# Joining the token shift of a projection tile from its PSUM bank on VectorE

## The chip, the cores and the metric

The kernel runs on all 8 cores of one Trainium2 chip. Each core computes 256 of the 2048 positions; the time is that of the slowest core, in device microseconds, the median of the runs.

## The reference

One layer of a hybrid encoder: an input projection, a bidirectional RWKV-7 scan beside a short convolution, an output projection, and a feed-forward block. The part that matters here is the centred token shift of the projected columns:

```python
def _token_shift(p, mu):
    """Centred token shift on projected columns: p + mu * (0.5*(p[t-1]+p[t+1]) - p)."""
    zeros = jnp.zeros_like(p[:, :1])
    prev = jnp.concatenate([zeros, p[:, :-1]], axis=1)
    nxt = jnp.concatenate([p[:, 1:], zeros], axis=1)
    return p + mu * (0.5 * (prev + nxt) - p)

h = _rmsnorm(x, norm1_w[l]); p = h @ w_in[l]
ps, pc = p[..., :D_SHIFTED], p[..., D_SHIFTED:]
ps = _token_shift(ps, mu_shift[l])
r, k, v, xw, xa, xg = jnp.split(ps, split_pts, axis=-1)   # then the scan over positions
```

## The kernel before

Each core needs the scan's state at both ends of its own 256 positions, so it first runs the scan over the seven other (foreign) segments of 256 positions, in `phase_far`, and then its own segment in `phase_own`. `phase_far` has 14 steps `k` of 128 positions, two chunks `x` of 64 in each, and each step has six slots `l` in which one level of a triangular inverse is computed: `level_x` (TensorE, L998), X and its block-diagonal copy Xbd (VectorE, L782 and L776), `level_g` (TensorE, L1007 and L1009), and an eviction to GV (ScalarE). Beside these, the slots carry pieces of the step before (residual, correct, run_x, run_u, run_s), of the step after (decayed, raised, scores, turn), and, through `beside(slot)`, the preparation of a segment ahead of the scan.

That preparation is counted in slots `i` of a segment, 12 slots apart from segment to segment, with 18 slots (`AHEAD`) before the scan starts. Slot `i` of segment `s` holds the projection of tile `n = 9 s + i` for i = 0 to 8: one tile of `wa`, four of `k`, four of `v`; the eighth segment (the core's own) has four `r` tiles more. So there are 76 tiles. A tile is 24 matmuls of 258 columns (256 positions and one on either side) into one of two PSUM banks `proj[n % 2]`, 12 in `beside(slot, 0)` and 12 in `beside(slot, 1)`. ScalarE evicts tile i in slot i + 1, and VectorE shifts it in slot i + 2, in `shift`.

The order is written out by hand: each engine has one program, the loops over slots fix what comes after what, and semaphores tie the engines. TensorE's slot is `level_x`, one of residual, correct and run_s, `beside(slot, 0)`, `level_g`, one of run_x and run_u, turn or scores, `beside(slot, 1)`. ScalarE's slot begins with `beside(slot)`. VectorE's slot ends with it: `level`, residual, low_n, correct, run_s, decayed and raised, scores and high_n come first. The semaphore `raw_full` counts tiles that ScalarE has evicted whole, `raw_free` those whose neighbours VectorE has added, and `shifted` those whose shift VectorE has finished.

For each tile ScalarE writes `raw` (all 258 columns divided by the weight scale, L496) and `dst = (1 - mu) p` (the 256 middle columns, through the helper on L447). VectorE then adds the two neighbours from `raw` into `sides` (L642), and `dst += 0.5 mu sides` (L644).

Of the kernel before, what the change touches and what calls it, by code (L numbers as in the profile page):

```python
# [18 lines left out]
ALU = mybir.AluOpType  # L19
ACT = mybir.ActivationFunctionType  # L20

NCORES = 8
P = 128
# [3 lines left out]
OWN = S // NCORES  # L27
# [3 lines left out]
SEGW = OWN + 2  # L31
# [11 lines left out]
WS = 64.0  # L43
# [3 lines left out]
NPC = 11  # L47
MU_WA, MU_G0, MU_G1 = HP * NPC, HP * NPC + 1, HP * NPC + 2
NCOL = HP * NPC + 3
# [11 lines left out]
F_KK, F_V, F_CUM, F_KD, F_B = range(5)  # L61
NF = 5
O_KK, O_V, O_R, O_CUM, O_KD, O_B = 0, 1, 2, 3, 5, 7
# [3 lines left out]
def after(eng, sem, value):  # L67

    if value > 0:
        eng.wait_ge(sem, value)  # L70
# [188 lines left out]
class ScanBuffers:  # L259


    def __init__(self, sc, consts):
        def pair(name, shape, dt=F32):
            return [sc.sb(f"{name}{x}", shape, dt) for x in range(2)]

        def quad(name, shape, dt=F32):
            return [pair(f"{name}{q}_", shape, dt) for q in range(2)]

        self.chan, self.ones, self.ident = consts
        self.half, self.rest = (sc.sb(n, [P, NCOL]) for n in ("half", "rest"))  # L270
        self.halve = sc.sb("halve", [P, 1])
        self.identh = sc.sb("identh", [P, P], F16)
        self.idents = sc.sb("idents", [P, C], F16)
        self.E, self.Ei, self.kkr = pair("E", [P, HP, C + 1]), pair("Ei", [P, HP, C]), pair("kkr", [P, HP, C])
        self.bk = pair("bk", [P, 2, HP, 2, C])
        self.X, self.Xbd = pair("X", [P, HP, C], F16), pair("Xbd", [P, HP, P], F16)
        self.R, self.Rbd = pair("R", [P, HP, C], F16), pair("Rbd", [P, HP, P], F16)
        self.Vbd = pair("Vbd", [P, HP, P], F16)
        self.TI = pair("TI", [P, HP, P])

        self.BT, self.Z = quad("BT", [P, 2, HP, C]), quad("Z", [P, 2, HP, C])
        self.Nh, self.Nl = quad("Nh", [P, HP, P], F16), quad("Nl", [P, HP, P], F16)
        self.GV = quad("GV", [P, 2, HP, C], F16)
        self.lam = [pair(f"lam{n}_", [P, HP, 1]) for n in range(3)]


def phase_far(nc, d, b, hT, far_t, own_t, rooms, wst, w_in, state, finished):
# [13 lines left out]
    NR = 3  # L301
    with ExitStack() as stack:
        sc = Scope(nc, stack, "far")
# [5 lines left out]
            return [pair(f"{name}{q}_", shape, dt) for q in range(2)]  # L309


        chan, half, rest, ones, halve = b.chan, b.half, b.rest, b.ones, b.halve
        idn, idh, ids = b.ident, b.identh, b.idents
        E, Ei, kkr, bk = b.E, b.Ei, b.kkr, b.bk
        X, Xbd, R, Rbd, Vbd, TI = b.X, b.Xbd, b.R, b.Rbd, b.Vbd, b.TI
# [6 lines left out]
        raw = [sc.sb(f"raw{n}", [P, SEGW]) for n in range(NR)]  # L322
        sides, wa = sc.sb("sides", [P, OWN]), sc.sb("wa", [P, OWN])
        xwa_hi, xwa_lo = sc.sb("xwa_hi", [P, OWN], F16), sc.sb("xwa_lo", [P, OWN], F16)
        K = sc.sb("K", [P, HP, OWN])
# [8 lines left out]
        proj = [sc.ps(f"proj{n}") for n in range(2)]  # L334
# [26 lines left out]
        factors_done = sc.sem("factors_done")  # L361
        block = stack.enter_context(nc.Block())

        def dest(a, one):

            if one < FAR:
                return far_t[one % 2][:, a, :, :]
            return own_t[:, {F_KK: O_KK, F_V: O_V, F_CUM: O_CUM, F_KD: O_KD, F_B: O_B}[a] + (one - FAR), :, :]
# [74 lines left out]
        def _(act):  # L443
            own = Chain(act, act_own)

            def copy(dst, src, sem, scale=1.0):
                nc.scalar.activation(dst, src, ACT.Copy, scale=scale).then_inc(sem, 1)  # L447
# [38 lines left out]
            def piece(s, i):  # L486
                if i == NORM_AT and s + 1 < NSET:
                    split_lora(s + 1)
                if s == FAR and R_AT - 2 <= i < R_AT - 2 + HP:
                    split_r(i - R_AT + 2)  # L490
                if 1 <= i <= NS or R_AT < i <= R_AT + HP:
                    j = i - 1 if i <= NS else NS + i - 1 - R_AT
                    n = NS * s + j
                    act.wait_ge(proj_done, n + 1)
                    after(act, raw_free, n - NR + 1)
                    nc.scalar.activation(raw[n % NR][:, :], proj[n % 2][:, 0:SEGW], ACT.Copy, scale=1 / WS)  # L496
                    name, h = (SHARED + EXTRA)[j]
                    if name == "wa":
                        after(act, xwa_lo_done, s)
                        dst, mu = wa[:, :], MU_WA  # L500
                    elif name == "k":
                        after(act, k_used, s)
                        dst, mu = K[:, h, :], h * NPC + MU_K
                    elif name == "r":
                        dst, mu = own_t[:, O_R, h, :], h * NPC + MU_R
                    else:
                        dst, mu = dest(F_V, s)[:, h, :], h * NPC + MU_V
                    copy(dst, proj[n % 2][:, 1:OWN + 1], raw_full, rest[:, mu:mu + 1])
                if i == 3:
                    act.wait_ge(shifted, NS * s + 1)  # L510
                    own.link(nc.scalar.activation(wa[0:64, :], wa[0:64, :], ACT.Tanh))
                    copy(xwa_hi[:, :], wa[:, :], xwa_hi_done)
                if 4 <= i < 4 + HP:
                    h = i - 4
                    act.wait_ge(shifted, NS * s + h + 2)
                    nc.scalar.activation(norm_of(s)[:, h, :], K[:, h, :], ACT.Square,
                                         scale=chan[:, h * NPC + K_K:h * NPC + K_K + 1]).then_inc(sq_done, 1)
                if LORA_AT < i <= LORA_AT + HP:
                    rates(s, i - LORA_AT - 1)
                if i == LORA_AT + HP + 1:  # L520
                    mixed_rates(s)
                if i == LORA_AT + HP + 2:
                    decay_logits(s)
                if i == NORM_AT + 3:

                    act.wait_ge(floored, 2 * s + 2)
                    sq = norm_of(s)
                    own.link(nc.scalar.activation(sq, sq, ACT.Ln))
                    nc.scalar.activation(sq, sq, ACT.Exp, scale=-0.5).then_inc(unit_done, 1)
                if s == FAR and BACK_AT < i <= BACK_AT + HP:  # L530
                    rates(FAR + 1, i - BACK_AT - 1)
                if s == FAR and i == BACK_AT + HP + 1:
                    decay_logits(FAR + 1)
                    mixed_rates(FAR + 1)
# [58 lines left out]
            for j in range(W_AHEAD):  # L593
                split_w(j)
            split_lora(0)
            act.wait_ge(factors_done, 4)
            for slot in range(AHEAD):
                if slot + W_AHEAD < NS:
                    split_w(slot + W_AHEAD)
# [29 lines left out]
        def _(dve):  # L629
# [7 lines left out]
            def shift(n, dst, mu):  # L637

                r = raw[n % NR]
                dve.wait_ge(raw_full, n + 1)  # L640
                after(dve, shifted, n)
                nc.vector.tensor_tensor(sides[:, :], r[:, 0:OWN], r[:, 2:SEGW], ALU.add).then_inc(raw_free, 1)  # L642
                dve.wait_ge(raw_free, n + 1)
                nc.vector.scalar_tensor_tensor(out=dst, in0=sides[:, :], scalar=half[:, mu:mu + 1], in1=dst,  # L644
                                               op0=ALU.mult, op1=ALU.add).then_inc(shifted, 1)

            def flat(t):
                return t.rearrange("p h t -> p (h t)")
# [173 lines left out]
                split_w(j)  # L822
            dve.wait_ge(par_in, 32)
            nc.vector.tensor_scalar(half[:, :], chan[:, :], 0.5, None, ALU.mult).then_inc(factors_done, 1)
            nc.vector.tensor_scalar(rest[:, :], chan[:, :], -1 / WS, 1 / WS, ALU.mult, ALU.add).then_inc(factors_done, 1)
            nc.vector.tensor_scalar(whole(par_half), whole(par), 0.5, None, ALU.mult).then_inc(factors_done, 1)
            nc.vector.tensor_scalar(whole(par_rest), whole(par), -1.0, 2.0, ALU.mult, ALU.add).then_inc(factors_done, 1)
            dve.wait_ge(factors_done, 4)
            split_lora(0)
            for slot in range(AHEAD):  # L830
                if slot + W_AHEAD < NS:
# [46 lines left out]
        def _(pe):  # L878
            def tile(s, j, part):

                n = NS * s + j
                if part == 0:
                    after(pe, raw_full, n - 1)
                    if j == 0 and s >= 2:
                        pe.wait_ge(hT_in[s % 2], 16 * (s // 2))
                    if s == 0 or j >= NS:
                        pe.wait_ge(w_lo_done, j + 1)
                place = j if j < NS else j - NS
                for k in range(KT // 2 * part, KT // 2 * part + KT // 2):
                    for t, (w, h) in enumerate(((w_hi, 0), (w_hi, 1), (w_lo, 0))):  # L890
                        ins = nc.tensor.matmul(proj[n % 2][:, 0:SEGW], w[:, place, k, :], hT[s % 2][:, h, k, :],  # L891
                                               start=(k == 0 and t == 0), stop=(k == KT - 1 and t == 2))
                if part:
                    ins.then_inc(proj_done, 1)
# [1404 lines left out]
```

## Time and profile before

| | |
|---|---|
| median of 3 runs | 1156.35 us |
| lowest and highest of them | 1154.86 and 1208.97 us |
| span of the profiled execution (core 4, the slowest) | 1154.0 us |
| spans of the 8 cores in it | 1135.7 to 1154.0 us |
| TensorE matmul busy | 979.6 us (85%) |
| VectorE busy | 825.2 us (72%) |
| ScalarE busy | 760.1 us (66%) |
| mean granted TensorE clock, core 4 | 0.877 |

The far stage runs from about 60 to 730 us, its scan from about 130 us. A granted clock of 1.00 is 2.4 GHz and 0.50 is 1.2 GHz; a value between is a mean over a stretch. Matmuls are pipelined, so that the duration of one is longer than its step in a row of them.

### The profile page before, as it was taken

Reading aid. Unit: us, or ns where it says so; the run is one execution under the profiler, and the core shown is the slowest. Engines: PE = TensorE matmul, PEld = TensorE weight load, DVE = VectorE, ACT = ScalarE, POOL = GpSimd, SP = SyncE. Lnnn points to the kernel's source line nnn. Section 1 sums busy time; section 2 is a strip of 40 time slices with the busy share of each in tenths; the row PEclk is TensorE's granted clock in tenths of the full one; section 3 lists DMA queues with packets and bytes.
Section 4 is the critical chain, followed back from the end, with each engine's and each line's share of the span. In section 5 each row is a group of like instructions: output and inputs, shape, how many; then the busy total and the mean of one; then the engine's idle time right before and its main releaser. Section 6 shows DMA issues by size and latency. Waiting matters only on the chain. (4 is left out here: it accounts for less than half of the span.)

```text
span 1154.0 us, 25711 instructions; the slowest of 8 cores (1135.7 to 1154.0 us)
## 1 busy us (share of the span) xinstructions
PE 979.6 (85%) x10312; PEld 803.6 (70%) x10312; DVE 825.2 (72%) x1950; ACT 760.1 (66%) x1566; POOL 8.8 (1%) x28
## 2 busy tenths in 40 slices
PE   2669988979989979989979979498898887999997
PEld 2657767768778767778768767487787754777774
DVE  4956678787778778768768767788977566665664
ACT  6756677876957967857867868366764564444443
POOL 0010000000000000000000000000000000000000
PEclk9779979998859979959969958699897798999999
DMA  9951010010000010010000010242002062755540
GB/s 262 325 156 47 2 47 2 2 47 2 17 31 2 6 44 2 6 43 2 1 11 2 4 71 2 73 141 74 2 2 74 2 235 98 263 193 216 200 148 37
DMA packets 19926, 83.45 MB, mean 72 GB/s; under 512 B 2992, under 2 KB 3632, under 8 KB 15456
## 3 DMA queue, kind: packets, MB, share of 16 engines
q1 hardware_dynamic: 19808, 81.80, 20.6%
q8 instruction: 83, 1.36, 0.5%
q14 instruction: 35, 0.29, 0.1%
HBM read 74.40 MB, written 7.39 MB: 71 GB/s over the span
## 5 line engine op out<-in xcount | busy, mean ns | idle before, releaser
L891 PE MATMUL far_proj<-all_hT,far_w_hi 128*128 128x258 f16 x1216 | 224.7, 287 | 13.2 <-DVE far_w_lo L818 9.1
L891 PE MATMUL far_proj<-all_hT,far_w_lo 128*128 128x258 f16 x608 | 173.2, 285 | 0.0
L782 DVE TENSOR_TENSOR scan_X<-far_pg,far_maskL 128x256 f16<-128x256 f32 x168 | 63.3, 418 | 115.4 <-PE far_pg L998 115.0
L447 ACT ACTIVATE scan_GV<-far_pg 128x512 f16<-128x512 f32 x168 | 91.5, 598 | 74.9 <-PE far_pg L1009 74.8
L891 PEld LDWEIGHTS far_proj<-all_hT,far_w_hi 128*128 128x128 f16 x1216 | 115.9, 103 | 35.2 <-DVE far_w_lo L818 9.4
L447 ACT ACTIVATE scan_Vbd<-scan_GV 64x256 f16<-64x256 f16 x280 | 115.7, 413 | 5.7
L776 DVE COPY scan_Xbd<-scan_X 64x256 f16<-64x256 f16 x336 | 73.6, 219 | 7.9
L986 PE MATMUL far_ring<-scan_kkr,scan_bk 128*128 128x64 f32 x448 | 77.5, 345 | 1.3 <-DVE scan_bk L764 0.7
L1007 PE MATMUL far_pg<-scan_X,scan_Vbd 128*128 128x64 f16 x560 | 51.4, 201 | 30.7 <-DVE scan_Xbd L776 28.9
L986 PEld LDWEIGHTS far_ring<-scan_kkr,scan_bk 128*128 128x128 f32 x448 | 73.1, 255 | 3.7 <-issue 1.0
L891 PEld LDWEIGHTS far_proj<-all_hT,far_w_lo 128*128 128x128 f16 x608 | 61.4, 101 | 11.4
L1007 PEld LDWEIGHTS far_pg<-scan_X,scan_Vbd 128*128 128x128 f16 x560 | 40.6, 102 | 39.9 <-DVE scan_Xbd L776 37.2
L2083 ACT ACTIVATE ffn_sig<-ffn_g 128x256 f32<-128x256 f32 x22 | 8.4, 383 | 72.8 <-PE ffn_u L2147 72.8
L1009 PE MATMUL far_pg<-scan_GV,scan_Xbd 128*128 128x64 f16 x560 | 51.1, 200 | 0.0
L253 PE MATMUL n_t<-n_ident,n_xn 128*128 128x128 f32 (+1 forms) x136 | 24.4, 363 | 29.6 <-DVE n_xn L223 16.6
L1201 ACT ACTIVATE scan_GV<-own_pg 128x512 f16<-128x512 f32 x48 | 26.2, 593 | 32.5 <-PE own_pg L1724 32.4
L496 ACT ACTIVATE far_raw<-far_proj 128x258 f32<-128x258 f32 x76 | 29.0, 382 | 27.8 <-PE far_proj L891 27.2
L253 PEld LDWEIGHTS n_t<-n_ident,n_xn 128*128 128x128 f32 (+1 forms) x136 | 23.5, 201 | 30.3 <-issue 24.8
L938 PE MATMUL far_pq<-far_Xs,scan_TI 128*64 128x64 f32 x448 | 31.1, 251 | 14.1 <-DVE scan_TI L813 13.1
L1583 PE MATMUL own_proj<-all_hT,own_w_hi 128*128 128x258 f16 x224 | 41.1, 285 | 0.4 <-DVE own_w_lo L1343 0.4
L1009 PEld LDWEIGHTS far_pg<-scan_GV,scan_Xbd 128*128 128x128 f16 x560 | 40.5, 103 | 0.5
L938 PEld LDWEIGHTS far_pq<-far_Xs,scan_TI 128*64 128x64 f32 x448 | 27.6, 159 | 17.0 <-issue 15.7
(359 smaller groups left out, 2717.3 us busy)
## 6 DMA issues: line engine op xcount, KB each, us to landing
all_arrays<-w_in SPq DMA_DIRECT2D x23, 512.0 KB, 4.6
n_x<-x SPq DMA_DIRECT2D x16, 512.0 KB, 6.7
all_ffn_st_gu<-w_gu SPq DMA_DIRECT2D x8, 1024.0 KB, 5.2
all_arrays<-w_gu SPq DMA_DIRECT2D x7, 1024.0 KB, 6.2
ffn_st_gu<-w_gu SPq DMA_DIRECT2D x7, 1024.0 KB, 4.8
s_hT<-n_hT SPq DMA_DIRECT2D x6, 1032.0 KB, 8.3
all_hT<-s_hT SPq DMA_DIRECT2D x6, 1032.0 KB, 4.9
all_ffn_st_d<-w_down SPq DMA_DIRECT2D x8, 512.0 KB, 5.7
```

What stands on the lines that cost most here:

```text
L253: ins = nc.tensor.transpose(ps[t % T][h][:, k, 0:r], xn[t % (2 * T)][0:r, kt * P:(kt + 1) * P], idn[0:r, 0:r])
L447: nc.scalar.activation(dst, src, ACT.Copy, scale=scale).then_inc(sem, 1)
L496: nc.scalar.activation(raw[n % NR][:, :], proj[n % 2][:, 0:SEGW], ACT.Copy, scale=1 / WS)
L776: nc.vector.tensor_copy(dst[hs, :, C * h:C * h + C], src[hs]).then_inc(sem, 1)
L782: nc.vector.tensor_tensor(X[x][:, :, :], px[x][:, :, :], mL[:, l:l + 1, :].broadcast_to((P, UN, C)), ALU.mult).then_inc(x_left, 1)
L891: ins = nc.tensor.matmul(proj[n % 2][:, 0:SEGW], w[:, place, k, :], hT[s % 2][:, h, k, :], start=(k == 0 and t == 0), stop=(k == KT - 1 an ...
L938: ins = nc.tensor.matmul(pq[hs, u, :], lhs(e, u), rhs(e, u), start=True, stop=True)
L986: ins = nc.tensor.matmul(ring[x][:, at:at + C], bk[x][:, e, u, :, :].rearrange("p a b -> p (a b)"), kkr[x][:, u, :], start=True, stop=True)
L1007: nc.tensor.matmul(pg[x][:, 0, u, :], Vbd[x][:, u, :] if l else idh[:, :], X[x][:, u, :], start=True, stop=True)
L1009: ins = nc.tensor.matmul(pg[x][:, 1, u, :], Xbd[x][:, u, :], GV[k % 2][x][:, 1, u, :] if l else ids[:, :], start=True, stop=True)
L1201: nc.scalar.activation(dst, src, ACT.Copy, scale=scale).then_inc(sem, 1)
L1583: ins = nc.tensor.matmul(bank[:, 0:SEGW], w[place][:, k, :], hT[:, i, k, :], start=(k == 0 and t == 0), stop=(k == KT - 1 and t == 2))
```

## The change

ScalarE writes one result for each tile in place of two: `raw`, now already multiplied by `0.5 mu / 64` per channel (`side`). VectorE's first instruction, the sum of the two neighbours, is as it was. Its second reads the 256 middle columns from the PSUM bank, multiplies them by `(1 - mu) / 64` (`rest`) and adds the sum. The bank is therefore in use until VectorE's second instruction is done, and TensorE's wait ahead of a tile is on `shifted` where it was on `raw_full`. ScalarE's two waits that guarded `wa` and `K` against being overwritten go, since VectorE alone writes these now.

```diff
@@ the buffers of both scan phases
-        self.half, self.rest = (sc.sb(n, [P, NCOL]) for n in ("half", "rest"))
+        self.half, self.rest, self.side = (sc.sb(n, [P, NCOL]) for n in ("half", "rest", "side"))
@@ ScalarE, piece(s, i)
                     n = NS * s + j
                     act.wait_ge(proj_done, n + 1)
                     after(act, raw_free, n - NR + 1)
-                    nc.scalar.activation(raw[n % NR][:, :], proj[n % 2][:, 0:SEGW], ACT.Copy, scale=1 / WS)
                     name, h = (SHARED + EXTRA)[j]
-                    if name == "wa":
-                        after(act, xwa_lo_done, s)
-                        dst, mu = wa[:, :], MU_WA
-                    elif name == "k":
-                        after(act, k_used, s)
-                        dst, mu = K[:, h, :], h * NPC + MU_K
-                    elif name == "r":
-                        dst, mu = own_t[:, O_R, h, :], h * NPC + MU_R
-                    else:
-                        dst, mu = dest(F_V, s)[:, h, :], h * NPC + MU_V
-                    copy(dst, proj[n % 2][:, 1:OWN + 1], raw_full, rest[:, mu:mu + 1])
+                    mu = {"wa": MU_WA, "k": h * NPC + MU_K, "v": h * NPC + MU_V, "r": h * NPC + MU_R}[name]
+                    copy(raw[n % NR][:, :], proj[n % 2][:, 0:SEGW], raw_full, side[:, mu:mu + 1])
@@ VectorE, shift(n, dst, mu)
                 nc.vector.tensor_tensor(sides[:, :], r[:, 0:OWN], r[:, 2:SEGW], ALU.add).then_inc(raw_free, 1)
                 dve.wait_ge(raw_free, n + 1)
-                nc.vector.scalar_tensor_tensor(out=dst, in0=sides[:, :], scalar=half[:, mu:mu + 1], in1=dst,
-                                               op0=ALU.mult, op1=ALU.add).then_inc(shifted, 1)
+                nc.vector.scalar_tensor_tensor(out=dst, in0=proj[n % 2][:, 1:OWN + 1], scalar=rest[:, mu:mu + 1],
+                                               in1=sides[:, :], op0=ALU.mult, op1=ALU.add).then_inc(shifted, 1)
@@ VectorE, ahead of the first slot
             nc.vector.tensor_scalar(half[:, :], chan[:, :], 0.5, None, ALU.mult).then_inc(factors_done, 1)
+            nc.vector.tensor_scalar(side[:, :], chan[:, :], 0.5 / WS, None, ALU.mult).then_inc(factors_done, 1)
@@ TensorE, tile(s, j, part)
                 n = NS * s + j
                 if part == 0:
-                    after(pe, raw_full, n - 1)
+                    after(pe, shifted, n - 1)
```

## Rows read from the trace of the kernel before

**Rows 1.** The page's first line: span of the slowest core.

```profile
span 1154.0 us, 25711 instructions; the slowest of 8 cores (1135.7 to 1154.0 us)
```

**Rows 2.** Windows: stretch, length, busy PE, PEld, DVE, ACT, POOL; clock; DMA share, GB/s.

```profile
180.00:720.00 540.00, 473.51 (x5633) 399.65 (x5629) 409.53 (x1137) 405.98 (x915) 0.00 (x0) 0.86 0.05 16
```

**Rows 3.** Waits from 180 to 720 us: total us, times, longest.

```profile
DVE scan_X L782 <- PE far_pg L998: 105.1, 56, 4.2
ACT scan_GV L447 <- PE far_pg L1009: 69.0, 45, 4.3
```

**Rows 4.** Windows: segment 5's slots i = 2 to 8, and its slot i = 3.

```profile
437.56:482.31 44.75, 42.06 (x562) 35.69 (x560) 34.43 (x105) 35.45 (x87) 0.00 (x0) 1.00 0.01 2
441.91:450.20 8.29, 6.91 (x94) 6.05 (x92) 7.17 (x23) 6.74 (x18) 0.00 (x0) 1.00 0.00 1
```

**Rows 5.** Timeline of TensorE (start, us): first matmul of tiles 47 to 53.

```profile
438.78 0.39 PE L891 MATMUL far_proj<-all_hT,far_w_hi 128*128 128x258 f16 x2
442.49 0.27 PE L891 MATMUL far_proj<-all_hT,far_w_hi 128*128 128x258 f16 x1
450.55 0.38 PE L891 MATMUL far_proj<-all_hT,far_w_hi 128*128 128x258 f16 x2
458.46 0.39 PE L891 MATMUL far_proj<-all_hT,far_w_hi 128*128 128x258 f16 x2
464.52 0.27 PE L891 MATMUL far_proj<-all_hT,far_w_hi 128*128 128x258 f16 x1
469.91 0.27 PE L891 MATMUL far_proj<-all_hT,far_w_hi 128*128 128x258 f16 x1
478.33 0.39 PE L891 MATMUL far_proj<-all_hT,far_w_hi 128*128 128x258 f16 x2
```

**Rows 6.** Timeline of VectorE: last shift instruction of tiles 45 to 51.

```profile
443.54 0.48 DVE L644 SCALAR_TENSOR_TENSOR far_wa<-far_sides,scan_half,far_wa 128x256 f32<-128x256 f32 x1
449.01 0.48 DVE L644 SCALAR_TENSOR_TENSOR far_K<-far_sides,scan_half,far_K 128x256 f32<-128x256 f32 x1
455.52 0.48 DVE L644 SCALAR_TENSOR_TENSOR far_K<-far_sides,scan_half,far_K 128x256 f32<-128x256 f32 x1
462.87 0.48 DVE L644 SCALAR_TENSOR_TENSOR far_K<-far_sides,scan_half,far_K 128x256 f32<-128x256 f32 x1
469.15 0.48 DVE L644 SCALAR_TENSOR_TENSOR far_K<-far_sides,scan_half,far_K 128x256 f32<-128x256 f32 x1
472.91 0.48 DVE L644 SCALAR_TENSOR_TENSOR all_arrays<-far_sides,scan_half,all_arrays 128x256 f32<-128x256 f32 x1
483.09 0.48 DVE L644 SCALAR_TENSOR_TENSOR all_arrays<-far_sides,scan_half,all_arrays 128x256 f32<-128x256 f32 x1
```

**Rows 7.** Timeline of VectorE: X in slots i = 3 and i = 4.

```profile
443.94 0.75 DVE L782 TENSOR_TENSOR scan_X<-far_pg,far_maskL 128x256 f16<-128x256 f32 x2
...
450.52 0.76 DVE L782 TENSOR_TENSOR scan_X<-far_pg,far_maskL 128x256 f16<-128x256 f32 x2 [1.02 <-PE far_pg L998]
```

**Rows 8.** Durations in ns (min/median/max) by line, whole execution.

```profile
L496 ACT ACTIVATE far_raw<-far_proj x76: 363/386/387, 74.7 to 723.3; 128x258 f32<-128x258 f32 x76
L447 ACT ACTIVATE far_K<-far_proj,scan_rest x32: 466/473/474, 76.9 to 632.0; 128x256 f32<-128x256 f32 x32
...
L642 DVE TENSOR_TENSOR far_sides<-far_raw x76: 361/425/427, 77.9 to 727.4; 128x256 f32<-128x256 f32 x76
L644 DVE SCALAR_TENSOR_TENSOR far_K<-far_sides,scan_half,far_K x32: 484/485/486, 80.4 to 643.3; 128x256 f32<-128x256 f32 x32
...
L782 DVE TENSOR_TENSOR scan_X<-far_pg,far_maskL x168: 411/416/425, 129.8 to 719.4; 128x256 f16<-128x256 f32 x168
```

**Rows 9.** Windows: slot i = 3 of segment 3; slot i = 10 of segments 2, 3.

```profile
264.95:275.96 11.01, 9.62 (x95) 8.15 (x93) 7.18 (x23) 6.75 (x18) 0.00 (x0) 0.74 0.01 1
...
231.60:238.74 7.14, 5.16 (x65) 4.43 (x64) 5.73 (x15) 5.66 (x13) 0.00 (x0) 1.00 0.49 187
318.40:328.33 9.93, 8.74 (x65) 7.74 (x64) 5.43 (x14) 4.57 (x9) 0.00 (x0) 0.50 0.10 41
```

More of the change, by code:

```diff
@@ L309, in quad @@
             return [pair(f"{name}{q}_", shape, dt) for q in range(2)]
-        chan, half, rest, ones, halve = b.chan, b.half, b.rest, b.ones, b.halve
+        chan, half, rest, side, ones, halve = b.chan, b.half, b.rest, b.side, b.ones, b.halve
         idn, idh, ids = b.ident, b.identh, b.idents
@@ L595, in _ @@
             split_lora(0)
-            act.wait_ge(factors_done, 4)
+            act.wait_ge(factors_done, 5)
             for slot in range(AHEAD):
@@ L827, in _ @@
             nc.vector.tensor_scalar(whole(par_rest), whole(par), -1.0, 2.0, ALU.mult, ALU.add).then_inc(factors_done, 1)
-            dve.wait_ge(factors_done, 4)
+            dve.wait_ge(factors_done, 5)
             split_lora(0)
```

## The prediction

> **What bounds the kernel now.** The span of the profiled execution is 1154.0 us [rows 1]; the three runs have a median of 1156.35 us, so 2.35 us lie around the span and I add them at the end. I read the stages by windows first. From 180 to 720 us, the far scan in its steady state, TensorE is busy 473.5 of 540 us, VectorE 409.5, ScalarE 406.0 [rows 2]. No engine is full, all are close to it, and what makes 540 us is how well their work overlaps. Next I read who waits for whom there. VectorE's largest wait, 105.1 us, is for TensorE's `level_x` (L998), and ScalarE's, 69.0 us, is for `level_g` (L1009) [rows 3]. So in this stage TensorE sets the pace and the other two follow it. TensorE's waits are small because the projection matmuls fill them: half a tile (`beside(slot, 0)`) stands in its queue right between `level_x` and `level_g`, that is, over the very time in which VectorE makes X and Xbd.
>
> Last I read the seven tile slots of one segment, i = 2 to 8, 437.56 to 482.31 us: TensorE is busy 42.06 of 44.75 us, at a granted clock of 1.00 (the windows run from the start of one `level_x` to the start of a later one) [rows 4]. That is the best stretch of the stage, and it is the one that the change touches.
>
> **What moves in the order.** Tile n's first half waited for `raw_full >= n - 1`, ScalarE's second copy of tile n - 2, which ScalarE does at the start of slot i - 1. Now it waits for `shifted >= n - 1`, VectorE's second shift instruction of tile n - 2. VectorE does that one in its slot i, the same slot as the waiting matmul, and `beside(slot)` is the last thing in VectorE's slot: X, Xbd, residual or correct, run_s, decayed and raised, scores all come first, and X cannot start before this slot's `level_x`. So TensorE, having issued `level_x` of slot i, must sit until VectorE has gone through the whole of its slot i. Behind the waiting matmul in TensorE's queue stand `level_g`, run_x or run_u, the next scores, the second half of the tile and the next `level_x`; ScalarE's GV evictions wait for `level_g`, and VectorE for the next `level_x`. There is no way around, since each queue runs in order. It is no deadlock, as nothing in VectorE's slot i before the shift needs anything that TensorE issues after this point.
>
> How late would it be? For tiles 47 to 53 (segment 5, i = 2 to 8) I take the start of the tile's first matmul [rows 5] and the end of the shift of the tile two before it (start plus 0.48) [rows 6]: 444.02 - 438.78 = 5.24; 449.49 - 442.49 = 7.00; 456.00 - 450.55 = 5.45; 463.35 - 458.46 = 4.89; 469.63 - 464.52 = 5.11; 473.39 - 469.91 = 3.48; 483.57 - 478.33 = 5.24. Sum 36.4 us.
>
> Not all of it is paid:
> - At i = 3 VectorE was behind from the slot before. X began at 443.94, against 441.91 for `level_x`, where a VectorE that is in step begins 0.32 after it (450.20 and 450.52) [rows 4, 7]. Waiting TensorE leaves no such backlog: -1.7.
> - TensorE's own idle time in these slots, 44.75 - 42.06 = 2.7, was mostly waiting for Xbd and TI, which will be ready: -2.7 [rows 4].
> - After i = 8 VectorE was behind too: its shift ended at 483.57, though `level_x` began at 482.31 and X could have followed at 482.63: -0.9 [rows 4, 6].
>
> That leaves 36.4 - 5.3 = 31.1 us a segment, or 4.45 us a tile. The first two tiles of each segment wait for shifts of the segment before, which are done, and the four r tiles are shifted a slot earlier, so they don't stall. Six segments have all seven slots in the scan and segment 1 has three (i = 6 to 8; its others come before the scan starts): 45 tiles, 45 x 4.45 = **200 us**. Before the scan tiles may stall too, by a few us in all, at a place that waits for weights; I take nothing for it.
>
> **The instructions themselves.** ScalarE loses a copy of 0.386 (constant scale) and one of 0.473 (scale from a pointer) per tile and gets one of the second kind [rows 8]: -0.39 us x 76 = -29 us of busy time. ScalarE waits for TensorE in this stage [rows 3], so I cost it at nothing; if it were all on the path it would be -29 us. VectorE's second instruction reads PSUM in place of SBUF. No row has this instruction with PSUM; the nearest are two additions or products of 256 columns, 0.416 from PSUM (L782) and 0.425 from SBUF (L642) [rows 8]. So 0.485 stays, with bounds of -0.01 and +0.07 (the spread between L642 and L644 of equal size), x 76: -1 to +5 us; I take 0. One more 128x47 instruction in the start-up is nothing.
>
> The Trainium skill, VectorE: DVE Perf Modes, section on the TRN2 errata, gives a PSUM source 120 cycles of fixed cost against 58 for SBUF, which speaks against the change: an estimate of 65 ns x 76 = 5 us more from that page. The two rows on this chip show no such difference.
>
> **The clock.** What I can't read off a queue is what TensorE does after the gaps. In the tile slots it has idled 2.7 us in all seven, at full clock [rows 4]. Now each slot has a gap of 3.5 to 5.3 us. The trace shows once what a lost clock costs there: slot i = 3 of segment 3 is the same work as in segment 5, but the grant fell to 1.2 GHz for part of it (mean 0.74) and it took 11.01 us against 8.29, with TensorE busy 9.62 against 6.91 [rows 4, 9]. That is 2.7 us for a slot that lost the clock for about half its length. From below the price is 0 (grant unchanged). From above, all of it runs at 1.2 GHz: slot i = 10 took TensorE 8.74 us at 0.50 and 5.16 at 1.00 [rows 9], a factor of 1.69, so 42.06 x 0.69 / 7 = 4.15 us a slot, 187 us for 45. I take the row of the like slot, 2.7 x 45 = **122 us**, as a slot still has 4 to 7 us of matmul work after its gap in which the grant can come back.
>
> **Sum.** 1154.0 + 200 + 122 = 1476 of span, and with the 2.35 about 1479 us: 28% slower.
>
> **Rivals.**
> - *The grant stays at full speed.* Only the stall is paid: 1156.35 + 200 = 1357 us. For it: slot i = 3 idles 1.4 us (8.29 - 6.91) and stays at 1.00 [rows 4]. Against it: the gaps are now three to four times as long, and come in each slot; and the same 1.4 us went with a lost clock in segment 3 [rows 9].
> - *The grant stays low through all tile slots.* 1156.35 + 200 + 187 = 1544 us. For it: in slot i = 10 TensorE was busy 8.74 of 9.93 us and yet at 0.50 throughout [rows 9]. Against it: that slot's work is mostly small and fp32 matmuls, while the tile slots are dense. The Trainium skill, TensorE: Matmul & The Clock Gate, section on HAM oscillation, says that groups of matmuls with a wait ahead of each find the clock throttled again at every group and start cold. By that rule every slot pays, and the time lies between my forecast and this rival; the slot of segment 3 agrees as far as one slot can.
> - *The stall hides.* The half tile only changes places with a wait that TensorE has anyway. That wait is 2.7 us in seven slots [rows 4], so at most 2.7 of 36.4 us hide; for "within 2%" the stalls would have to stay under 0.5 us a tile. It would give 1156 to 1175 us.
> - *Faster.* ScalarE's evictions are what `level_x` really waits for, and -29 us comes through: 1127 us. It decides if VectorE's shift of tile n - 2 ends before TensorE comes to tile n, a lateness of zero or less, as now for a segment's first two tiles only. Against it: 3.5 to 7 us late, in all seven slots [rows 5, 6].
>
> **How the numbers follow.** Forecast (stall and a clock that is lost and regained, 1420 to 1515): 0.62. Low throughout, 1515 to 1560: 0.16. Grant unchanged or nearly, 1340 to 1420: 0.14. Hidden: 0.04. Faster: 0.02. Beyond 1560 (the low grant spreading into the slots around): 0.02. Predicted time 1479 us. The range reaches to the edge of the low-throughout case and into the case of the unchanged grant, 1385 to 1550, which leaves out under 2 in 10. About 2% is what a measurement of this kernel can tell from no change; faster by more than that 0.02, within it 0.04, slower 0.94.
>
> **What would show it.** In the profile after, TensorE waits for L644's successor (the second shift instruction) at the projection matmul, some 45 times, 3.5 to 5.3 us each, about 210 us in all; the waits of TensorE on Xbd shrink; VectorE's wait on `level_x` grows from 105 to some 300 us, since both now alternate. The granted clock from 180 us to the scan's end falls from 0.86 to about 0.7; at 0.85 the first rival holds, under 0.6 the second. The far stage ends 300 us later while the stages behind it keep their lengths. The second shift instruction stays at 0.48 to 0.55 us. I am wrong if VectorE reaches the shift ahead of the rest of its slot, or if the wait is on an earlier tile than I read.

## The result and the profile after

The changed kernel takes 1408.3 us (median of 4 runs, 1407.16 to 1430.17) against 1155.7 us: a ratio of 1.2178, 95% interval 1.2152 to 1.2204. It is slower by 22%. The span of its profiled execution is 1407.1 us (core 5), 253.1 us above that of [rows 1]. In some runs of these kernels the cores of one die are some per cent slower from a point behind the far scan on; the times, ratios and spans of the experiments are those of the undisturbed runs and cores, as far as they can be told apart (a time is the median of such runs).

The page of the changed kernel, its first line, the engines' busy time, and the rows of TensorE, VectorE and ScalarE in 40 slices:

```profile
span 1407.1 us, 25636 instructions; the slowest of 8 cores (1396.7 to 1407.1 us)
PE 1014.0 (72%) x10312; PEld 810.1 (58%) x10312; DVE 826.0 (59%) x1951; ACT 738.6 (52%) x1490; POOL 8.8 (1%) x28
PE   3468676676667566666756666667798888799997
DVE  5845383366338436633843664387798755766564
ACT  7534483365348336534733653585477646654443
PEclk9789687898889889888988988878798859899999
```

VectorE has the same 826 us of work as before, ScalarE 21 us less, and yet TensorE, busy 473.5 of 540 us in the scan before [rows 2], is now at 5 to 7 tenths in most slices of the far stage: the engines take turns. The waits from 180 to 930 us say on whom (columns as in [rows 3]):

```profile
DVE scan_X L772 <- PE far_pg L989: 319.9, 60, 8.4
ACT scan_GV L447 <- PE far_pg L1000: 304.6, 54, 8.3
...
PE far_proj L882 <- DVE far_K L634: 122.5, 24, 5.3
...
PE far_proj L882 <- DVE all_arrays L634: 51.7, 12, 5.2
...
PE far_proj L882 <- DVE far_wa L634: 31.4, 6, 5.2
```

TensorE waits 42 times, 205.6 us in all (4.9 us on average), for L634, which is VectorE's second shift instruction. VectorE's wait for `level_x` has grown from 105.1 us [rows 3] to 319.9, ScalarE's for `level_g` from 69.0 to 304.6: they pay TensorE's stall back to it.

One slot shows the order. This is VectorE's timeline of slot i = 3 of segment 5 after the change, and under it three rows of TensorE's in the same slot:

```profile
589.86 0.76 DVE L772 TENSOR_TENSOR scan_X<-far_pg,far_maskL 128x256 f16<-128x256 f32 x2 [5.09 <-PE far_pg L989]
590.53 0.97 DVE L766 COPY scan_Xbd<-scan_X 64x256 f16<-64x256 f16 x4
591.53 0.42 DVE L795 TENSOR_TENSOR scan_R<-scan_idents,far_pq 128x256 f16<-128x256 f16 x1
...
594.02 0.42 DVE L754 TENSOR_TENSOR scan_bk<-all_arrays,scan_Ei 64x256 f32<-64x256 f32 x1
594.47 0.43 DVE L632 TENSOR_TENSOR far_sides<-far_raw 128x256 f32<-128x256 f32 x1
594.93 0.48 DVE L634 SCALAR_TENSOR_TENSOR far_K<-far_proj,scan_rest,far_sides 128x256 f32<-128x256 f32 x1
603.15 0.75 DVE L772 TENSOR_TENSOR scan_X<-far_pg,far_maskL 128x256 f16<-128x256 f32 x2 [7.73 <-PE far_pg L989]
...
589.54 0.40 PE L989 MATMUL far_pg<-scan_GV,scan_Nh 128*128 128x64 f16 x8
595.48 0.61 PE L882 MATMUL far_proj<-all_hT,far_w_hi 128*128 128x258 f16 x2 [5.19 <-DVE far_K L634]
...
602.83 0.34 PE L989 MATMUL far_pg<-scan_GV,scan_Nh 128*128 128x64 f16 x6
```

VectorE does 5.5 us of work from X to the shift without a gap; TensorE's tile starts as the shift ends, at 595.48; then VectorE has nothing for 7.7 us until TensorE has come round to the next `level_x`. Before, the two halves of this slot ran at the same time.

The windows of segment 5 after the change (columns as in [rows 2]): its slots i = 2 to 8, its slot i = 3, then that slot cut at the gap's end and at the return of the clock, then the slots i = 9 to 13:

```profile
578.29:665.84 87.55, 53.16 (x562) 42.49 (x560) 35.71 (x107) 33.69 (x80) 0.00 (x0) 0.84 0.00 1
589.54:602.83 13.29, 8.10 (x94) 6.94 (x92) 5.24 (x17) 6.49 (x16) 0.00 (x0) 0.87 0.00 0
...
589.54:595.48 5.94, 0.75 (x23) 0.63 (x20) 5.24 (x17) 3.48 (x9) 0.00 (x0) 0.96 0.00 0
595.48:598.40 2.92, 2.92 (x19) 2.15 (x20) 0.00 (x0) 0.00 (x0) 0.00 (x0) 0.50 0.00 0
598.40:602.83 4.43, 4.43 (x57) 4.16 (x55) 0.00 (x0) 3.01 (x7) 0.00 (x0) 1.00 0.00 0
...
665.84:701.18 35.34, 26.65 (x346) 22.11 (x346) 30.21 (x76) 28.42 (x59) 0.00 (x0) 0.95 0.11 38
```

The last of these had no row among those of before; here it is for the kernel before, with its slot i = 9 alone:

```profile
482.31:525.14 42.83, 36.78 (x345) 30.85 (x345) 31.30 (x79) 29.41 (x61) 0.00 (x0) 0.64 0.09 32
...
482.31:492.50 10.19, 8.44 (x73) 7.41 (x73) 6.95 (x21) 8.54 (x21) 0.00 (x0) 0.65 0.27 90
```

The seven tile slots take 87.55 us where they took 44.75 [rows 4]. TensorE is idle 87.55 - 53.16 = 34.4 us of it, where it was 2.7. Its work has grown from 42.06 to 53.16 us, since the clock is at 1.2 GHz for the first 3 to 4 us after each gap (2.92 us in the slot i = 3) and then at 2.4 GHz again. The five slots after them have become shorter, 35.34 against 42.83 us, for they now run at a mean clock of 0.95 where they ran at 0.64. In slot i = 9, where VectorE now comes on time, TensorE waits for Xbd half as long; its row before the change and after it:

```profile
484.68 0.20 PE L1007 MATMUL far_pg<-scan_X,scan_Vbd 128*128 128x64 f16 x1 [1.61 <-DVE scan_Xbd L776]
```

```profile
667.36 0.20 PE L998 MATMUL far_pg<-scan_X,scan_Vbd 128*128 128x64 f16 x1 [0.77 <-DVE scan_Xbd L766]
```

The scan also starts later, by 14.1 us on the slowest core; the first `level_x` before and after:

```profile
129.50 0.44 PE L998 MATMUL far_pg<-scan_idents,scan_Nh 128*128 128x64 f16 x8
```

```profile
143.57 0.56 PE L989 MATMUL far_pg<-scan_idents,scan_Nh 128*128 128x64 f16 x7
```

Added up over the whole execution, by the starts of `level_x` on the slowest core of each: up to the first one +14.1, the 45 tile slots 286.5 to 560.0 = +273.5, the slots between them up to segment 7's 240.4 to 208.1 = -32.3, the rest 497.6 to 495.5 = -2.1; together 253.2 of the 253.1 us. (On the other seven cores the slots between took 222.6 to 236.3 us before and take 208 now, so they gained 15 to 28 us.)

### The profile page after: what moved, and what is told of

It reads as the page before. It is cut to its first block and busy times, and to the rows that moved or that the text cites. A ratio compares the mean times of both kernels' runs of the same rounds, so it can differ in the third digit from the quotient of the medians.

```text
span 1407.1 us, 25636 instructions; the slowest of 8 cores (1396.7 to 1407.1 us)
## 1 busy us (share of the span) xinstructions
PE 1014.0 (72%) x10312; PEld 810.1 (58%) x10312; DVE 826.0 (59%) x1951; ACT 738.6 (52%) x1490; POOL 8.8 (1%) x28
## 5 line engine op out<-in xcount | busy, mean ns | idle before, releaser
L882 PE MATMUL far_proj<-all_hT,far_w_hi 128*128 128x258 f16 x1216 | 275.8, 329 | 241.4 <-DVE far_K L634 130.3
L882 PEld LDWEIGHTS far_proj<-all_hT,far_w_hi 128*128 128x128 f16 x1216 | 130.2, 115 | 282.8 <-DVE far_K L634 133.7
L882 PE MATMUL far_proj<-all_hT,far_w_lo 128*128 128x258 f16 x608 | 200.1, 329 | 0.0
L882 PEld LDWEIGHTS far_proj<-all_hT,far_w_lo 128*128 128x128 f16 x608 | 71.1, 117 | 20.4
L998 PEld LDWEIGHTS far_pg<-scan_X,scan_Vbd 128*128 128x128 f16 x560 | 50.1, 115 | 29.4 <-DVE scan_Xbd L766 25.8
L447 ACT ACTIVATE far_raw<-far_proj,scan_side 128x258 f32<-128x258 f32 x76 | 36.0, 474 | 45.5 <-PE far_proj L882 44.7
L977 PE MATMUL far_ring<-scan_kkr,scan_bk 128*128 128x64 f32 x448 | 56.2, 279 | 0.4 <-DVE scan_bk L754 0.4
L977 PEld LDWEIGHTS far_ring<-scan_kkr,scan_bk 128*128 128x128 f32 x448 | 52.4, 192 | 2.4 <-issue 0.7
L1192 ACT ACTIVATE scan_GV<-own_pg 128x512 f16<-128x512 f32 x48 | 26.1, 593 | 31.9 <-PE own_pg L1715 31.7
L929 PE MATMUL far_pq<-scan_Z,far_Q 128*64 128x64 f32 x448 | 33.1, 260 | 6.1 <-DVE scan_Z L716 4.6
L632 DVE TENSOR_TENSOR far_sides<-far_raw 128x256 f32<-128x256 f32 x76 | 32.1, 423 | 8.1 <-ACT far_raw L447 6.3
```

Source lines behind the costliest of these rows:

```text
L929: ins = nc.tensor.matmul(pq[hs, u, :], lhs(e, u), rhs(e, u), start=True, stop=True)
L977: ins = nc.tensor.matmul(ring[x][:, at:at + C], bk[x][:, e, u, :, :].rearrange("p a b -> p (a b)"), kkr[x][:, u, :], start=True, stop=True)
L998: nc.tensor.matmul(pg[x][:, 0, u, :], Vbd[x][:, u, :] if l else idh[:, :], X[x][:, u, :], start=True, stop=True)
```

## The experiments

**The wait alone.** The kernel before, with only TensorE's wait changed:

```diff
-                    after(pe, raw_full, n - 1)
+                    after(pe, shifted, n - 1)
```

> The kernel before with one line changed: TensorE's wait ahead of a tile is on the shift (shifted), as in the changed kernel; ScalarE still writes two results and VectorE still joins from SBUF. Theory A (the wait is the whole loss): the time of the changed kernel, 1408 us within 1% (ScalarE's extra copy stays hidden). Rival B (reading the bank on VectorE, or the shorter ScalarE work, has a part in it): between 1156 and 1395 us.

1404.1 us (one run, so no ratio): 0.3% under the changed kernel, within the 1% that theory A allows. Four cores of the profiled run have spans of 1394.1 to 1398.6 us, against 1396.7 to 1407.1 us for the cores of the changed kernel. Segment 5 on core 0, tile slots and the slots behind them:

```profile
571.46:659.01 87.55, 53.15 (x562) 42.47 (x560) 35.71 (x107) 35.89 (x87) 0.00 (x0) 0.84 0.00 1
659.01:694.34 35.33, 26.65 (x345) 22.14 (x345) 30.20 (x76) 29.06 (x61) 0.00 (x0) 0.95 0.10 39
```

87.55 and 35.33 us, TensorE busy 53.15 and 26.65: the changed kernel to a hundredth, with the old arithmetic. So the wait alone brings the whole loss; who multiplies what, and from which memory, adds nothing to it. Rival B falls.

**The shift first.** The changed kernel, with VectorE's shift ahead of X in its slot:

```diff
+                    shifts(AHEAD + LV * k + l)        # the shift of slot i, taken out of piece()
                     level(k, l)
```

> The changed kernel with VectorE's shift put at the head of its slot (ahead of X) in place of its end, before the scan too; all instructions and the waits stay. Theory A (TensorE waits for what stands ahead of the shift in VectorE's queue): the stall goes but for about 1.5 us a segment at i = 3, where VectorE is a little behind, and the time is 1145 to 1170 us. Rival B (the path through the bank itself is long): over 1250 us.

1161.2 us, ratio to before 1.0069 (1.0035 to 1.0103). Segment 5 of its slowest core:

```profile
444.79:489.54 44.75, 41.89 (x562) 35.74 (x560) 34.74 (x106) 33.40 (x80) 0.00 (x0) 1.00 0.01 2
489.54:530.42 40.88, 33.27 (x345) 27.93 (x345) 31.08 (x79) 28.66 (x59) 0.00 (x0) 0.75 0.09 33
```

The same instructions with the same semaphores, and the tile slots are back at 44.75 us. So the stall is what stands ahead of the shift in VectorE's queue. The small loss that is left lies before the scan (below): the first `level_x` is at 129.3 to 137.9 us on the eight cores, where the kernel before has 124.3 to 130.3.

**Half a dose.** The changed kernel, with the shift behind X and Xbd:

```diff
                     level(k, l)
+                    shifts(AHEAD + LV * k + l)
```

> The changed kernel with VectorE's shift right behind X and Xbd in the scan's slots (at the end of the slot before the scan, as it was). Theory A: a half dose. The shift ends 0.3 + 1.7 + 0.9 = 2.9 us after level_x begins, 1.8 to 2.4 us after TensorE would begin the tile; some 2.0 us x 45 = 90 us, plus 14 us before the scan: 1230 to 1270 us. Rival B (the wait is not of VectorE's slot but of a round trip that costs the same wherever the shift stands): near 1408 us.

1264.1 us, ratio 1.0979 (1.0886 to 1.1073). On core 0 segment 5's tile slots take 60.91 us, 16.2 more than 44.75, or 2.3 us a tile where 2.0 were expected; 4.2 to 4.3 of the 16.2 are slower work (46.23 against 41.89 to 42.06 busy), the rest is idle:

```profile
498.69:559.60 60.91, 46.23 (x562) 38.62 (x559) 35.14 (x107) 33.62 (x80) 0.00 (x0) 0.92 0.01 2
```

The loss follows the shift's place, as theory A has it.

**Work in the gap.** The changed kernel with matmuls that compute nothing needed:

```diff
+                    if not part and s >= 2 and i in (2, 3, 4):
+                        pe.wait_ge(sm_read, 6 * s)
+                        for m in range(36):
+                            nc.tensor.matmul(small[:, 0:OWN], w_hi[:, i, m % KT, :], hT[s % 2][:, 0, m % KT, 0:OWN],
+                                             start=True, stop=True)
```

> The changed kernel with 36 extra matmuls of 256 columns (3.9 us at full clock) on TensorE ahead of the waiting tile at i = 2, 3 and 4 of segments 2 to 7, into a bank that nobody reads then. The gap of 5 to 6 us shrinks to 1 to 2 us there. Theory C (the clock lost in the gap costs 1.2 to 1.6 us in each of these slots): the clock stays at 1.00 there and the time falls by some 4.5 us a segment, 27 us in all, to about 1381 us, with more work done. Rival D (the gap costs nothing beyond itself): 1408 us or more.

The ratio to before, 1.2144 (1.1944 to 1.2344), is too wide to decide. The time is 1387.8 us (one run), 20 below the changed kernel, and in the profiled run six cores are at 1379.8 to 1384.7 us where the changed kernel's are at 1396.7 to 1407.1. The windows show where this comes from. Segment 5 on core 0, slots i = 2 to 4 and i = 5 to 8, and under them the same two stretches of the changed kernel:

```profile
561.34:594.69 33.35, 29.61 (x350) 26.12 (x348) 16.20 (x49) 14.17 (x34) 0.00 (x0) 1.00 0.00 1
594.69:645.36 50.67, 32.05 (x322) 24.73 (x319) 19.51 (x58) 19.47 (x46) 0.00 (x0) 0.76 0.00 1
```

```profile
578.29:616.25 37.96, 22.19 (x243) 18.73 (x241) 16.20 (x49) 14.21 (x34) 0.00 (x0) 0.87 0.00 1
616.25:665.84 49.59, 30.97 (x322) 23.76 (x320) 19.51 (x58) 19.48 (x46) 0.00 (x0) 0.83 0.00 1
```

With 108 matmuls more the three slots are 4.6 us shorter, at a clock of 1.00 where it was 0.87. That is the expected price of the lost clock, about 1.5 us a slot. The slots behind them give 1.1 us of it back, at a lower clock than they had, so a segment gains 3.5 us and not 4.5; six segments make 21 us, which is the 20 of the total.

**The stretch before the scan.** The kernel before, with the new wait for the 15 tiles ahead of the scan only:

```diff
-                    after(pe, raw_full, n - 1)
+                    after(pe, shifted if n < 15 else raw_full, n - 1)
```

> The kernel before with TensorE's wait on the shift for the 15 tiles ahead of the scan alone; all other tiles wait for ScalarE as before. Theory A (the first level_x came 14 us later for the wait on VectorE, which does weight splits and segment 0's preparation ahead of those shifts): the first level_x 10 to 15 us later than before, 1164 to 1172 us. Rival E (the first level_x differs from core to core and run to run anyway, or the new instructions cause it): 1156 us.

1174.7 us, ratio 1.0172 (1.0108 to 1.0236), a little above the 1164 to 1172 that were expected; where the rest comes from is open. The first `level_x` comes at 139.3 to 143.6 us on the eight cores, where the kernel before has 124.3 to 130.3 and the changed one 138.2 to 143.6. So these 15 waits cost 12 to 18 us on a core, 14 on average, and the rest of the kernel doesn't make them good. The waits of the changed kernel from 60 to 144 us name the places:

```profile
PE far_proj L882 <- DVE far_wa L634: 11.0, 2, 7.4
...
PE far_proj L882 <- DVE far_K L634: 3.5, 1, 3.5
```

TensorE waits for the shift of the first tile (`wa`) of segments 0 and 1 and of one `k` tile of segment 0; in VectorE's queue they stand behind weight splits or, for segment 1, behind the preparation of segment 0.

**The old arithmetic with the shift first.** The kernel before, edited as e2:

> The kernel before (two results by ScalarE, TensorE's wait on ScalarE) with the shift at the head of VectorE's slot. It differs from the changed kernel with that order by the data path and the wait alone. If the new data path is worth nothing in the scan, the tile slots take 44.75 us a segment here as there, and the time is 1148 to 1160 us; if ScalarE's relief is worth something, this one is slower in the tile slots.

1144.4 us, ratio 0.9925 (0.9875 to 0.9975), a little under the 1148 to 1160 that were expected. Segment 5's tile slots on its slowest core:

```profile
436.43:481.18 44.75, 42.05 (x562) 35.67 (x560) 34.73 (x106) 35.48 (x87) 0.00 (x0) 1.00 0.01 2
```

44.75 us with 87 ScalarE instructions as with 80 in e2. ScalarE's relief is worth nothing in a tile slot that keeps its clock.

**VectorE on time at i = 9.** e2 and e6, each with the shifts of i = 9 and 10 back at the slot's end:

```diff
-                    if 3 + HP <= i < 3 + 2 * HP:      # in shifts(), ahead of level
+                    if 3 + HP <= i < NS:              # i = 9 and 10 go back into piece(), behind level
```

> The changed kernel with the shift at the head of VectorE's slot for i = 2 to 8 and at its end for i = 9 and 10, so that X of slot 9 has no shift ahead of it. Theory F (the changed kernel's slots i = 9 to 1 were 6.4 us a segment shorter since VectorE came to slot 9 on time, TensorE had no gap there and kept its clock): those slots take some 35.3 us in place of 36 to 42, 20 to 30 us less in all: 1130 to 1145 us. Rival G (they were shorter because the long stall ahead let ScalarE and VectorE catch up): as with the shift first throughout, 1161 us.

> The kernel before with the order of the previous run: shift first for i = 2 to 8, last for i = 9 and 10; ScalarE's two results and TensorE's wait on ScalarE stay. Theory F: slots i = 9 to 1 at some 35.3 us, and no late start before the scan: 1120 to 1138 us, faster than both kernels. Rival G: 1156 us.

e7: 1132.8 us, ratio 0.9861 (0.9779 to 0.9944). e8: 1138.8 us, ratio 0.9868 (0.9819 to 0.9917). Segment 5 of e7, tile slots and the five slots behind them:

```profile
426.74:471.49 44.75, 41.89 (x562) 35.76 (x560) 34.73 (x106) 33.38 (x80) 0.00 (x0) 1.00 0.01 2
471.49:506.91 35.42, 26.75 (x346) 22.15 (x346) 31.09 (x79) 28.51 (x59) 0.00 (x0) 0.95 0.11 38
```

The non-tile slots take 34.7 to 38.7 us from segment 4 on, on all cores of both, where the kernel before has 36.2 to 42.8, without any long stall ahead of them. Theory F stands, rival G falls: the changed kernel's shorter slots came from a VectorE that reaches slot 9 on time. e7's time is in the expected 1130 to 1145 us, though its first `level_x` is still at 132.5 to 137.1 us; e8's is just above the expected 1120 to 1138, since it loses the clock at i = 3 in 19 of 48 segments (below).

**The best of them.** e7, but the 15 tiles ahead of the scan keep ScalarE's two results and the old wait:

```diff
-                    after(pe, shifted, n - 1)
+                    after(pe, shifted if n >= OLD + 2 else raw_full, n - 1)      # OLD = 15
```

> The kernel of e7 (joined from the bank, shift first for i = 2 to 8), but the 15 tiles ahead of the scan keep ScalarE's two results and TensorE's wait on ScalarE. Theory A on the stretch before the scan: the first level_x comes at 124 to 131 us again in place of 133 to 137, some 7 us, and the rest is as in e7: 1140 to 1147 us. Rival: the late first level_x is made good later anyway: 1151 us, as e7.

1123.9 us, ratio to before 0.9747 (0.9701 to 0.9794): faster than both kernels. Its first `level_x` is at 122.7 to 128.1 us, some 9 us ahead of e7's, and e7's 1132.8 less these 9 is the time. It lies under the expected 1140 to 1147 because that was counted down from 1151 us for e7, the median of all its runs.

> The kernel of e8 again, on the same chip as e9, to tell whether the joined path is worth anything once the order is the same: 1147 us, equal to e9 if ScalarE's relief is worth nothing; 3 to 8 us above e9 if the clock that e8 lost at i = 3 in some segments (47.5 us in place of 44.75) is due to ScalarE's second copy.

e8 again, on the chip of e9: 1138.8 us, ratio 0.9878 (0.9837 to 0.9920). The two intervals don't meet: with this order the joined kernel is the faster one. Of the 14 us between the mean core spans of their profiled runs, 9 lie in the tile slots and 5 in the slots between. What the tile slots lose, the slot i = 3 of segment 5 shows, first in e8b, then in e9:

```profile
433.91:445.08 11.17, 9.75 (x94) 8.29 (x92) 7.20 (x23) 6.75 (x18) 0.00 (x0) 0.73 0.00 0
```

```profile
422.06:430.35 8.29, 6.74 (x94) 6.14 (x92) 7.16 (x23) 6.59 (x17) 0.00 (x0) 1.00 0.00 0
```

In the two-result kernel this slot lost the clock in 25 of 48 segments (8 cores, segments 2 to 7; tile slots of 47.4 to 47.8 us in place of 44.75), in e9 in none. In both TensorE idles once in the slot, 1.18 us ahead of `level_g` in e8b, 1.43 us ahead of the tile, waiting for the shift, in e9. The three joined kernels with the shift first (e2, e7, e9) have this gap of 1.43 us and lost the clock there in none of 144 segments. But the kernel before and e6 have the same gap ahead of `level_g` as e8b, and lost it in 8 and in 1 of 48. So the second copy of ScalarE doesn't decide by itself, and against e6's order joining gains almost nothing in the tile slots; that the place of the gap decides is only argued, and what else does is open.

## Why the prediction was right or wrong

The range, 1385 to 1550, holds 1408.3 us, and the sign is right. The predicted time is 71 us too high (its terms add up to 1478, one less than it says). The time lies just outside the forecast's own band of 1420 to 1515, in that of the unchanged grant; but that rival doesn't hold, since the clock falls in each of the seven slots. Step by step:

- *The order* was read rightly: TensorE waits in its slot i for the end of VectorE's slot i, 4.9 to 5.3 us at six of the seven positions and 3.4 at i = 7, and everything behind it moves. e1 shows that this wait brings the whole loss, e2 and e3 that the shift's place sets its size.
- *The stall's size* was right. Forecast: 36.4 - 1.7 - 2.7 = 32.0 us more idle time in seven slots. Measured: 34.4 - 2.7 = 31.7, or 204 us for 45 tiles; in the steady scan the waits on L634 come to 205.6 where "about 210" were named.
- *The two instructions*: the shift from PSUM takes 0.484 (0.482 to 0.485), where it took 0.485 from SBUF [rows 8], so the term of 0 holds. The 65 ns that I worked out as an estimate from the Trainium skill, VectorE: DVE Perf Modes, section on the TRN2 errata, are not there. ScalarE's relief, forecast as 29 us (its busy time fell by 21), did nothing in the changed kernel (e1 against it).
- *The clock* is the term that was mis-sized. I took 2.7 us a slot from the one slot of [rows 9] that had lost it; measured were (53.16 - 42.06) / 7 = 1.6 us, 71 us in place of 122. The mechanism was right: it falls in each gap, as the rule that I drew on from the Trainium skill, TensorE: Matmul & The Clock Gate, section on HAM oscillation, would have it. But in slot i = 3 the clock was back 2.9 us after TensorE's restart, whereas the slot of [rows 9] ran 5 to 6 us at 1.2 GHz. After the gap comes the dense half tile; that this is the reason is argued, not shown. e4 shows the price apart from the gap, 1.5 us a slot.
- *The slots behind the tile slots* are what I left out. I counted 0.9 us a segment for VectorE's backlog at i = 9. In fact VectorE's backlog makes TensorE's gap in slot 9 1.6 us long in place of 0.77, and behind it the kernel before loses its clock for slots 9 to 11 of segment 5; without it the five slots there are 7.5 us shorter, and up to segment 7 it is -32 us. e7 and e8 show it without the stall. This and the quicker return kept the mean clock from 180 to 930 us at 0.86, where I named 0.7.
- *Before the scan* I took nothing, "a few us in all"; it was 14 (e5).

In sum: 204 + 71 + 14 - 34 = 255, against the forecast's 322 and the measured 253.

## What to carry to other kernels

When a buffer's last reader moves to another engine, look not at how long the new reader takes but at where it stands in its engine's queue: here 0.48 us of work that comes 5 us late in a slot cost 200 us, and the same instruction at the head of the slot cost nothing in the scan. With a hand-written order, move the release to the head of the consumer's slot before judging the data path; here that alone turned 1.22 into 1.007. With the two shifts behind the tile slots and the tiles ahead of the scan put right as well it became 0.975, but the old arithmetic in that order reaches 0.988: half of the gain is the order's. And look at the clock on both sides of a stall, for a gap a microsecond long elsewhere can be worth as much as the instructions that are saved.

## What was not expected of the hardware

Behind a small idle gap TensorE's clock can stay low for much longer than the gap. In the kernel before, the gap of 1.6 us at i = 9 was followed by a fall of the clock within the slot in 30 of 48 segments, and the slot took 9.3 to 10.2 us; in the other 18 the same gap left the clock at 1.00 and the slot took 7.03. In the changed kernel, e7, e8 and e9 the gap there is 0.77 us, the clock never fell, and the slot takes 6.19. At i = 3 a gap of 1.14 to 1.18 us went with a lost clock in 1 (e6), 8 (before), 19 (e8) or 25 (e8b) of 48 segments, while one of 1.43 us at another place of the same slot never did; what makes the difference between these counts is open. And 36 matmuls a slot that compute nothing needed made three slots 4.6 us shorter (e4).
